# A decoder block on one core: u, v and the gate on u as seven half-size products each

### What does this kernel compute?

```python
h = rms_norm(x, g_mix[l])                       # (512, 1024)
z = h @ w_in[l]                                 # (1024, 4800)
u, v, q_lat, kv_lat, k_rope, gate_a, gate_b = jnp.split(z, offs, axis=-1)
y_a = spatial_gating(gelu(u), gelu(v), ...)     # v: layer norm, then mixed along the rows
y_b = mla_attention(q_lat, kv_lat, k_rope, ...) # 8 heads
x = x + (sigmoid(gate_a) * y_a + sigmoid(gate_b) * y_b) @ w_o[l]
x = x + moe(rms_norm(x, g_ffn[l]), ...)         # 64 experts, 8 of them for each row
x = x + sigmoid(rms_norm(x, g_ple_in[l]) @ w_ple_gate[l]) * rms_norm(p[l] @ w_ple_proj[l], g_ple_out[l])
```

### Which lines change?

The rows of h (512 by 1024) and the weights of v, of u and of gate_a (1024 by 1024 each) are cut into halves in both directions, and each of the three products of two-by-two blocks is formed from seven block products instead of eight, with the sums of Strassen's method in Winograd's form. A block product is 256 rows by 512 of the inner dimension by 512 columns: 2 row tiles by 4 k by 3 instructions, 24 in all, where a chunk of 512 columns had 96. gate_b stays as it was (chunks 8 and 9).

What stands in the program now, pass by pass (p = 0 for v, 1 for u, 2 for gate_a):

- TensorE runs the products "11", "T1", "T2", "21", "22", "T3", "T4" in this order (`product`), each into its own pair of banks.
- "11", "21" and "22" are the weights' quarters; "T1" to "T4" are sums of quarters. VectorE adds T1 and T2 of pass 0, and T2 and T4 of every pass (`add_weights`, two instructions of 128x1024 each). Five sums (T3 of pass 0, T1 and T3 of passes 1 and 2) are made by transfers that GpSimd issues and that add 1 MB from device memory onto the quarter that lies in the buffer (`accum_op=ALU.add`); each waits for the one before it.
- All seven operands are split into high and low parts (`high_part`, `low_part`). The row sums S1 to S4 are made once, by VectorE (`rows_1` to `rows_4`), and split as well.
- The results are put together by VectorE: 14 instructions of 128x512 a pass that read a bank (`add_products`, with X, Y and W as partial sums); ScalarE copies "11" out (`first_product_out`) and applies gelu or sigmoid to the finished quarters (`gelu`). The gate on u is multiplied from the buffer (`gated_quad`).
- The gain `gmix` is now applied to the rows, in eight small instructions a row tile on ScalarE and on VectorE, and no longer to the weights; the weights' splits take two k at a time.
- The x rows are overwritten by weights in the passes and loaded again afterwards. Moved behind the passes: the latents' norms, v's statistics (three tiles before the split of chunk 9, the last after it) and v's layer norm, the loads of its gain and bias, and the GpSimd work that waits for the rope tables. The rope angles are made at the end of pass 0. TensorE's transposes of the third and fourth row tile come earlier in chunk 0.

```diff
+        PRODUCTS = ("11", "T1", "T2", "21", "22", "T3", "T4")
+        PRODUCT_BANK = {"11": 0, "T1": 4, "T2": 2, "21": 6, "22": 0, "T3": 4, "T4": 6}
...
+            def pairs_loads():
...
+                for p in range(2, NP):
+                    sp.wait_ge(pj_done, products_done(p - 2, "T4"))
+                    half_load(v2(xr_, p % 2 * 2 * D, HK, 512), half_chunk(p, "11"), ld_w0[0], 16 + 16 * p)
...
+                    sp.wait_ge(pj_done, products_done(p - 1, "T3"))
+                    half_load(v2(win1, 0, HK, 512), half_chunk(p, "12"), ld_w0[1], 32 + 16 * p)
...
+            sp.wait_ge(pj_done, products_done(NP - 1, "T4"))
+            sp.wait_ge(lat_n, 3)
+            for t in range(NT):
+                rows_of_x(t)
...
+            def add_weights(p, name):
+
+                if p == 0:
+                    pool.wait_ge(*added(0, "T1"))
+                    pool.wait_ge(*raw_landed(0, "21"))
+                else:
+                    pool.wait_ge(weight_sum, 16 * LANDED.index((p, name)))
+                    pool.wait_ge(*(raw_landed(p, "12") if name == "T3" else (ld_w0[0], 16 + 16 * p)))
+                dst = (v2(ya_, 2 * D, HK, 512) if p == 0 else v2(win1, 0, HK, 512)) if name == "T3" else v2(xr_, p % 2 * 2 * D, HK, 512)
+                pool.dma_start(dst, half_chunk(p, "22" if name == "T3" else "12"), accum_op=ALU.add).then_inc(weight_sum, 16)
...
+            for p in range(NP):
+                gelu(p, "11")
+                if p + 1 < NP:
+                    high_part(p + 1, "11", products_done(p, "T2" if p else "21"))
+                else:
+                    split(FIRST)
+                gelu(p, "12")
+                if p + 1 < NP:
+                    high_part(p + 1, "T1", products_done(p, "T3"))
+                gelu(p, "22")
+                gelu(p, "21")
+                if p + 1 < NP:
+                    first_product_out(p + 1)
+                    high_part(p + 1, "T2", products_done(p, "T4"))
+                    high_part(p + 1, "21", products_done(p + 1, "T1"))
+                    high_part(p + 1, "22", products_done(p + 1, "T1"))
+                    high_part(p + 1, "T3", products_done(p + 1, "21"))
+                    high_part(p + 1, "T4", products_done(p + 1, "22" if p + 1 == NP - 1 else "T2"))
...
+            for p in range(NP):
+                add_products(p, "X")
+                add_products(p, "Y")
+                low_part(p, "T3")
+                add_products(p, "11")
+                low_part(p, "T4")
+                if p + 1 < NP:
+                    low_part(p + 1, "11")
+                if p == 2:
+                    gated_quad("11")
+                add_products(p, "12")
+                if p + 1 == NP:
+                    split(FIRST)
+                add_products(p, "22")
+                add_products(p, "W")
+                if p + 1 < NP:
+                    low_part(p + 1, "T1", products_done(p, "22"))
+                    add_weights(p + 1, "T2")
+                add_products(p, "21")
+                if p == 0:
+                    means_and_angles()
...
+                if p + 1 < NP:
+                    low_part(p + 1, "T2", products_done(p + 1, "11"))
+                    add_weights(p + 1, "T4")
+                    low_part(p + 1, "21")
+                    low_part(p + 1, "22")
...
+                for t in range(NT - 1):
+                    v_stats(t)
+                split(9)
+                v_stats(NT - 1)
...
+                        w_hi, w_lo = B_HI[p][name][k // 2][1][:, k % 2, :], B_LO[p][name][k // 2][1][:, k % 2, :]
+                        b_ = bank[b0 + i][:, :]
+                        pe.matmul(b_, a_hi, w_hi, start=(k == 0), stop=False)
+                        pe.matmul(b_, a_lo, w_hi, start=False, stop=False)
+                        last = pe.matmul(b_, a_hi, w_lo, start=False, stop=(k == HK - 1))
+                last.then_inc(pj_done, 2 if name == "T4" else 1)
```

More of the change, by code:

```diff
@@ L218, in hybrid_block_kernel @@
+        s_raw, s_lo = ({n: v2(z[0][i], z[1], HK, HT) for n, z in S_AT.items()} for i in range(2))
+        s_hi = {n: v2(z[2], z[3], HK, HT) for n, z in S_AT.items()}
         ident, ones = sb("ident", P), sb("ones", P)
@@ L1217, in split @@
[L1217 to L1223 removed]
+                    for i in range(4):
+                        k = 4 * half + i
+                        last = dve.scalar_tensor_tensor(LO_OF[k][:, q], bank[4 + T % 2][:, i * P:(i + 1) * P], gmix[:, k:k + 1],
+                                                        hT_hi[:, k, q].bitcast(F32), ALU.mult, ALU.subtract)
@@ new lines, in rows_1_begin, with rows_1, rows_2 @@
+            def rows_1_begin():
+                for i in range(2):
+                    dve.wait_ge(tr_free[i], NT)
+                link(dve.tensor_tensor(S1, row_hi(lower, second), row_hi(upper, second), ALU.subtract))
+            def rows_1():
+                link(lower_lo(S1, second, ALU.add))
+                dve.tensor_tensor(S1, S1, row_lo(0, second), ALU.subtract).then_inc(combined, 1)
+            def rows_2():
+                dve.wait_ge(*added(0, "S1", 0))
+                link(dve.tensor_tensor(S2, S1, row_lo(0, first), ALU.add))
+                dve.tensor_tensor(S2, S2, row_hi(upper, first), ALU.add).then_inc(combined, 1)
@@ new lines, in rows_3, with rows_4 @@
+            def rows_3():
+                link(dve.tensor_tensor(S3, row_hi(upper, first), row_hi(upper, second), ALU.subtract))
+                link(dve.tensor_tensor(S3, S3, row_lo(0, first), ALU.add))
+                dve.tensor_tensor(S3, S3, row_lo(0, second), ALU.subtract).then_inc(combined, 1)
+            def rows_4():
+                dve.wait_ge(*added(0, "S2", 0))
+                link(dve.tensor_tensor(S4, S2, row_hi(lower, first), ALU.subtract))
+                lower_lo(S4, first, ALU.subtract).then_inc(combined, 1)
@@ new lines, in low_part @@
+            def low_part(p, name, room=None):
+                if room is not None:
+                    dve.wait_ge(pj_done, room)
+                if name[0] == "S":
+                    dve.wait_ge(hi_ready, split_count(HIGHS, p, name))
+                    dve.tensor_tensor(s_lo[name], s_raw[name], s_hi[name].bitcast(F32), ALU.subtract).then_inc(lo_ready, 1)
+                    return
+                for part in range(2):
+                    dve.wait_ge(hi_ready, split_count(HIGHS, p, name, part))
+                    reader = {"11": None if p else "T1", "21": "T4", "22": "T2"}.get(name)
+                    if reader is not None:
+                        dve.wait_ge(*added(p, reader, part))
+                    dve.tensor_tensor(B_LO[p][name][part][1], B_RAW[p][name][part][0], B_HI[p][name][part][1].bitcast(F32),
+                                      ALU.subtract).then_inc(lo_ready, 1)
@@ new lines, in add_products, with read @@
+            def add_products(p, quad):
+                product = {"X": "T2", "Y": "T1", "11": "21", "12": "22", "22": "T3", "W": "T3", "21": "T4"}[quad]
+                if quad not in ("Y", "W"):
+                    dve.wait_ge(pj_done, products_done(p, product))
+                for i in range(2):
+                    C11, C12, C21, C22 = (quad_place(p, z, i) for z in ("11", "12", "21", "22"))
+                    b_ = bank[PRODUCT_BANK[product] + i][:, :]
+                    def read(what):
+                        dve.wait_ge(sum_read, 12 * p + SUM_READ[what] + i + 1)
+                    if quad == "X":
+                        dve.wait_ge(pj_free[i], 4 + 2 * p)
+                        dve.tensor_tensor(C21, b_, C12, ALU.subtract).then_inc(pj_free[2 + i], 2)
+                        continue
+                    if quad == "Y":
+                        dve.wait_ge(pj_free[2 + i], 4 + 2 * p)
+                        last = dve.tensor_tensor(C22, C21, b_, ALU.subtract)
+                    elif quad == "11":
+                        last = dve.tensor_tensor(C11, b_, C12, ALU.add)
+                    elif quad == "12":
+                        read("11")
+                        last = dve.tensor_tensor(C12, C22, b_, ALU.subtract)
+                    elif quad == "22":
+                        read("12")
+                        last = dve.tensor_tensor(C22, C22, b_, ALU.subtract)
+                    elif quad == "W":
+                        read("Y")
+                        last = dve.tensor_tensor(C21, b_, C21, ALU.subtract)
+                    else:
+                        read("W")
+                        last = dve.tensor_tensor(C21, b_, C21, ALU.add)
+                    last.then_inc(sum_read, 1)
```

454 lines of the change are left out of this document (349 added, 105 removed).

### What did one profiled run look like?

How to read it: one execution, slowest core, us unless ns; L and a number is a source line. 1 busy time by engine, 2 the same in 40 slices (tenths; PEclk the granted TensorE clock), 3 DMA queues, 4 the chain that set the end, 5 groups by cost and what they waited for, 6 DMA issues and landing times.

```text
span 1108.7 us, 17836 instructions
## 1 busy us (share of the span) xinstructions
PE 1092.9 (99%) x5488; PEld 914.7 (83%) x5488; DVE 861.2 (78%) x1239; ACT 787.0 (71%) x1270; POOL 423.6 (38%) x477
## 2 busy tenths in 40 slices
PE   7999999999999999999999999999999999999998
PEld 7988888878778888888888888888888888888787
DVE  4535532278765468999999999999999999999865
ACT  6644433357654343888888898889888988888772
POOL 1120000015276003355556555555655555555400
PEclk9999999999999999999999999999999999999999
DMA  7422422112402259999999999999999999999632
GB/s 251 153 76 76 142 85 76 29 57 71 158 1 71 101 225 381 356 377 382 394 393 388 391 393 388 391 391 393 395 396 396 396 394 393 392 393 359 192 151 76
DMA packets 72130, 291.60 MB, mean 263 GB/s; under 512 B 15187, under 2 KB 20598, under 8 KB 47126
## 3 DMA queue, kind: packets, MB, share of 16 engines
q1 hardware_dynamic: 52672, 254.13, 57.3%
q0 software_dynamic: 18768, 34.79, 12.5%
q10 hardware_dynamic: 646, 2.12, 0.5%
HBM read 284.61 MB, written 42.07 MB: 295 GB/s over the span
## 4 chain that ended last, share of the span: by engine, by line
PE 93%; DVE 3%; ACT 2%; POOL 1%; issue 1%; DMA 0%; ACTq 0%; POOLq 0%; DVEq 0%
PE bank L2065 11%; PE bank L2067 11%; PE bank L2066 11%; PE bank L1752 7%; PE bank L1789 6%; PE bank L1793 6%; PE bank L1790 6%; PE bank L2093 5%; PE bank L2091 5%; PE bank L2092 5%; PE bank L2030 5%; PE bank L1743 2%; PE bank L1944 1%; PE bank L2163 1%; PE bank L2165 1%; PE bank L2164 1%
## 5 line engine op out<-in xcount | busy, mean ns | idle before, releaser
L1624 DVE TENSOR_TENSOR arena_r<-arena,win_r 128x1024 fp32r<-128x1024 f32 x252 | 292.0, 1221 | 21.9 <-ACT win_r L1082 19.1
L1082 ACT ACTIVATE win_r<-arena 128x1024 fp32r<-128x1024 f32 x252 | 246.5, 1069 | 0.5 <-DMA resid<-in_w_exp_up 0.5
L2065 PE MATMUL bank<-win_r,work_r 128*128 128x512 f32 x512 | 206.5, 403 | 0.6 <-issue 0.6
L2066 PE MATMUL bank<-win_r,x_low_r 128*128 128x512 f32 x512 | 199.5, 390 | 0.0
L2067 PE MATMUL bank<-arena_r,work_r 128*128 128x512 f32 x504 | 197.4, 392 | 0.0
L1604 DVE TENSOR_TENSOR arena_r<-arena,hT_r 128x1024 fp32r<-128x1024 f32 x128 | 150.5, 1217 | 0.5 <-ACT hT_r L1090 0.5
L733 POOL DMA_INDIRECT moe_sum<-ya,sidx x64 | 111.5, 1743 | 102.7 <-ACT ya L1118 86.0
L1789 PE MATMUL bank<-arena_r,hT_r 128*128 128x512 f32 (+2 forms) x320 | 121.9, 381 | 2.2 <-DVE win_r L1222 2.1
L1790 PE MATMUL bank<-arena_r 128*128 128x512 f32 (+2 forms) x320 | 121.1, 378 | 0.0
L1793 PE MATMUL bank<-win_r,hT_r 128*128 128x512 f32 (+2 forms) x320 | 121.0, 378 | 0.0
L2067 PEld LDWEIGHTS bank<-arena_r,work_r 128*128 128x128 f32 x504 | 94.6, 188 | 21.7
(11 more groups left out here) (321 smaller groups left out, 2213.4 us busy)
## 6 DMA issues: line engine op xcount, KB each, us to landing
arena<-in_w_exp_down SPq DMA_DIRECT2D x64, 1024.0 KB
arena<-in_w_exp_gate SPq DMA_DIRECT2D x63, 1024.0 KB
arena<-in_w_exp_up SPq DMA_DIRECT2D x63, 1024.0 KB
win<-in_w_in SPq DMA_DIRECT2D x8, 2048.0 KB, 7.8
win<-in_w_o SPq DMA_DIRECT2D x2, 2048.0 KB, 7.9
arena<-in_w_ple_gate SPq DMA_DIRECT2D x2, 2048.0 KB, 13.7
arena<-moe_sum SPq DMA_DIRECT2D x7, 512.0 KB, 7.0
win<-in_mla_w_qb SPq DMA_DIRECT2D x4, 576.0 KB, 4.0
```

What stands on the lines that cost most here:

```text
L1082: act.activation(gu_hi[n % 2][:, :, cols], raw[:, :, cols], ACT.Copy).then_inc(gu_hi_r, 1)
L1624: dve.tensor_tensor(low_[:, :, cols], raw[:, :, cols], gu_hi[n % 2][:, :, cols].bitcast(F32), ALU.subtract).then_inc(gu_lo_r, 1)
L2065: pe.matmul(b_, x_hi[:, k, :], w_hi, start=(k == 0), stop=False)
L2066: pe.matmul(b_, x_lo[:, k, :], w_hi, start=False, stop=False)
```

### How long did it take before?

| what | value |
|---|---|
| median of 3 runs | 1110.3 us (1110.11 to 1111.04) |
| the profiled execution, its own time | 1110.49 us |
| its span, first to last instruction | 1108.7 us |
| TensorE busy | 1092.9 us, 99% of the span |
| VectorE busy | 861.2 us, 78% |
| ScalarE busy | 787.0 us, 71% |
| GpSimd busy | 423.6 us, 38% |
| chunks 2 to 9 of the projection | 44.89 to 219.22 us of the span |
| expert loop | about 450 to 1046 us |

### Did it help?

Run time went down by 1.4%.

The changed kernel takes 1094.64 us (median of 4 runs, 1094.17 to 1095.76) against 1110.44 us (4 runs, 1110.11 to 1111.04): a ratio of 0.986, 95% interval 0.984 to 0.988. The profiled execution took 1094.87 us, its span is 1093.1 us. A later set of runs gave 1094.67 us (1094.38 to 1094.77); the experiments are compared with that. They ran on several chips, and the kernel before, run beside each, had medians from 1110.07 to 1111.06 us, so a difference of less than a microsecond between two totals says little, and the traces have to carry it.

What follows compares the result with a forecast made beforehand. TensorE alone was taken to bound the projection's wide chunks. 1110.5 - 16.3 for removed instructions + 0.3 lost ahead of chunk 1 = 1094.5 us; forecast 1092.5 to 1097 (chance 0.67), range 1092.5 to 1102.

Steps and rivals of the forecast that it cites:

- What is removed: Projection's wide chunks: 72 fewer TensorE matrix instructions at 0.227 us each, 16.3 us saved, all on the path.
- What is added on VectorE: Passes: 28.7 us of VectorE sums against 38.1 a pass; pass 0 has 49 us, fitting only by an early start.
- Wholes and halves: VectorE's sums or differences of 128x1024 out of the buffers, 1.13 us, and of 128x512, also from a bank, 0.60 us.
- The tightest spot: T2 in passes 1 and 2: its two halves take 3.4 and 4.5 us in a window of 5.45.
- What is moved: the front: Ahead of chunk 1: 1/rms at 26.5, margin about nothing; 0.3 us lost, bounds of 1.5 lost or gained.
- What is moved: the seam: Behind pass 2: norms and statistics run during chunks 8 and 9, layer norm ends at 195, eight us remain.
- The adding transfers: GpSimd's five 1 MB transfers in the passes: 10 us each, one after another; nothing waits below some 23 us each.
- the formula: At a us per adding transfer, the fifth lands at 38.5 + 5a, then 13.3 us; 30 gives 1137; chance 0.05.
- The late issue: First adding transfer held up until about 77, T3 17 us late, 1111 us; part of a rival with chance 0.05.
- VectorE late: Passes: VectorE instructions 1.15 times as long beside GpSimd, 2 to 6 us of waiting, 1097 to 1104; chance 0.17.
- Given back at the seam: Behind chunk 9: moved norms end over 8 us late, the attention waits for v, 1096 to 1101; chance 0.08.
- No gain: Passes: the 21 product starts each wait 0.7 us or so, the saving is eaten, 1108 to 1112; chance 0.03.

Runs made afterwards that it cites:

- the last run: Changed kernel with whole-instruction row-tile take-outs, VectorE multiplying in the gains, twelve identity transposes and the second row tile one k step earlier: 1095.12 us.

### Why the prediction held, step by step

The forecast was 1094.5 us, the time is 1094.64. The mechanism held: TensorE's instruction count at an unchanged price, with nothing waiting. That the sum is met within 0.2 us is in part luck: between the profiled executions the gain is 15.6 us where 16.0 was forecast, since the front lost 0.5 more than its term and what follows chunk 9 0.2, of which the stretch gave 0.2 back.

- **What is removed.** 72 x 0.227 = 16.3; the stretch lost 16.5, and taking one pass out gave back 5.43 for 24 instructions. The step stands, price and all: with the order high, low, high, which no run varied, the instructions of a product cost what those of a chunk cost.
- **What is added on VectorE.** Wholes and halves held: two low parts 2.35 us together. The layout of pass 0 said 42.4, 51.9 and 69.3 for the ends of the low parts; they end at 43.1, 52.6 and 70.2, late by 0.7 to 0.9 throughout, as much as the front was. The angles end at 91.35 (said: 90.7). The room that the layout saw was there: three and a half to four us at "22" and T3, two at T2 of pass 1. What it did not say is that these are not separate: VectorE's list runs nearly without a wait from the one to the other.
- **The tightest spot** was named rightly: T2 of pass 1 is where the first extra work surfaced, with 1.0 us of it at the angles and 2.5 ahead.
- **What is moved: the front.** This step was mis-sized. It put 0.3 lost, by a late 1/rms; measured were 0.8 lost (in nine executions 0.1 to 1.5), and TensorE does not wait at chunk 1 at all; it comes to it 0.8 later, at 31.42. 1/rms did come at 27.2, later still than the 26.5 that I gave it, and cost nothing. The cost lay in a part of the change that I had not priced: the row tiles' take-outs in four small pieces, 1.8 us by the run without them, against some 1.0 that the rest of the new order gains. The loss lay within the bounds of 1.5 either way, the reason did not.
- **What is moved: the seam.** Layer norm to end at 195: 195.5. The 8 us that were to remain ahead of chunk 9's end are there, and 10.2 to the first use of v; past those each us counted, and more.
- **The adding transfers.** Taken at 10 us, measured 8.7 to 11.0, the first issued at 40.69 and not at 38.5. The statement that nothing waits below 23 us each was wrong, and by the prediction's own numbers: 23 fits the second transfer, (86 - 38.5) / 2 = 23.8, but the fifth, wanted at 143, allows only (143 - 38.5) / 5 = 20.9. At 21.6 on average (19.3 to 24.5) TensorE waited some 4 us for them, at T1 of pass 2, which needs the fourth transfer, and at T2, which stands behind it. The forecast, with half of that, is not touched by it. As a slope the formula holds: with the first issue where the trace has it, 31.4 us each give 1146 against 1149.
- **The late issue.** It did not come: VectorE's list has no wait from 38.56 to 77.3 us in this trace, and GpSimd issued transfers at 40.69, 49.69 and 61.11, in 1.27 to 1.56 us each. The Trainium skill, SBUF — State Buffer, section Who interferes with whom, has GpSimd starved of its port, and the transfers that it issues stalled, by VectorE, but reports that its probe saw this with `tensor_copy` and not with `tensor_tensor`. The prediction left that second half out and took the rule for one that would hold here; VectorE's list in that time is all TENSOR_TENSOR, and the trace agrees with the section.
- **The rivals.** VectorE late: work put in by hand shows that lateness past a margin is paid in full and more, but the slowing that the rival took from the earlier trace rows was not seen, since a pair of wholes costs 2.35 us in the passes as in the earlier trace rows; no run had GpSimd computing beside them. Given back at the seam: its price was real, its condition was missed by 10 us. No gain: the 21 starts have no wait at all.

The later stages took the gain as a whole: what follows chunk 9 takes 889.5 us before and 889.6 after. As the prediction said, what is saved ahead of the expert loop moves it.

### What carries over to other kernels?

Where one engine is busy for all of a stretch, the worth of removed instructions is their count times the distance of starts, provided the engines that feed it are laid out instruction by instruction and the list is read as one chain: room at one point is not room again at the next. A condition on a row of transfers has to be worked out for each of them. And a rewrite that splits a cheap instruction into four small ones, for a factor that used to ride along elsewhere, is to be priced where it stands first in a chain, since there it is not hidden.

### What did the hardware show beside that?

A wait of TensorE can cost more than itself. In the passes and at the seam the granted clock fell to its lower level behind waits of 2.9, 3.0, 3.4 and 3.7 us and all longer ones (0.50 in the 4 us behind a gap of 14.9 us), and in the passes seven to fourteen starts lay about 0.43 us apart, 1.4 to 2.8 us more. Behind waits of 0.7 and 1.2 it did not fall, and behind one of 3.1 us it did not either; but in the front of the last run it read 0.51 behind a wait of only 1.6 us. So the length of the wait alone does not decide it, and what does the rows do not show.

An accumulating transfer of 1 MB landed in 8.7 to 11.0 us beside 5.4 for a plain one from another queue. In pieces issued one by one it took 19 to 24.5 us by four of 256 KB and 31 by eight of 128 KB.
